# One transfer for the norm weights and the first input block, and the first block's weight split on VectorE

## The chip, the cores and the metric

The kernel runs on all eight cores of one Trainium2 chip as a single program without exchange between the cores: core c computes 64 of the 512 output rows. The metric is the device time of the slowest core in microseconds. The kernel before takes 365.79 us (median of 3 runs, 365.36 to 365.81).

## What is computed

One layer of a hybrid trunk for 512 tokens of width 1024, all in float32. Cut to what matters here:

```python
hn = rms_norm(h, norm_mix[i])                 # x * rsqrt(mean(x*x) + eps) * norm_mix
proj = hn @ w_in[i]
gq, gk, gv, glr, gog, aq, ak, av = jnp.split(proj, SPLIT_POINTS, axis=-1)
o_gla = gla_group(gq, gk, gv, glr, ...)       # gated linear attention
o_att = band_attention(aq, ak, av, rel_bias[i])
h = h + jnp.concatenate([o_gla, o_att], axis=-1) @ w_out[i]
h = h + peer_ffn(rms_norm(h, norm_ffn[i]), ...)   # 16 of 16384 expert rows for each of 8 heads
gate = jax.nn.sigmoid(rms_norm(h, norm_ple[i]) @ w_ple_gate[i])
h = h + (p[i] @ w_ple[i]) * gate
return rms_norm(h, final_norm)
```

Four norm weights of length 1024 (norm_mix, norm_ffn, norm_ple, final_norm) are used along the way; the change is about how they reach the core.

## The kernel before

Every core reads all tokens up to and including its own chunk, padded in front with zeros. The work is written out by hand for five engines, each with its own list of instructions; semaphores order them. TensorE multiplies float32 as two rounded parts: a matrix m is split into a high part (a rounded copy, type fp32r) and a low part (m minus the high part), and a product is three passes, high by high, low by high and high by low. The factor of the RMS norm that depends on the token is applied after the product, so x only has to be multiplied by norm_mix before the split.

The first product is the one that this change touches. It computes six 128 by 512 outputs (the keys of both attention kinds) over a contraction of 1024, in eight blocks d of 128. The names:

- `first` in HBM holds for each block d and each of the 128 partitions a row of 1280 numbers: 512 of x transposed, then 768 of weights (three units of 256 columns). `F`, on the page `x_t_first_weights`, is its copy in SBUF; the SyncE queue loads it block by block (L355), each block with its own semaphore `s_first[d]`. After block 0 the same queue loads `gain_t`, on the page `gains_t` (L357): the four norm weights, transposed to 32 numbers for each partition.
- ScalarE makes for each block `XH`, `xg_t_high`: x times norm_mix, rounded (L855), and then `FH`, `first_high`: the rounded weights, 768 numbers for each partition (L856). Ahead of block 0 it waits for the norm weights.
- VectorE makes for each block `FL`, `first_low`: weights minus `FH` (L1077), and `XL`, `xg_t_low` (L1080).
- GpSimd makes for each block `XO`, the core's own 64 columns of x times norm_ffn (L442), needed much later.
- TensorE first runs four matmuls on ones (L526) and then three passes of six matmuls for each block (L536): `FH` by `XH`, `FL` by `XH`, `FH` by `XL`, 144 matmuls in all. The first of them waits for `s_hi0` (FH) and `s_xh` (XH). After them come a small matmul group that spreads the token factors (L544) and the other projections.

Later stages: attention, output projection, the search for experts, and from then on 64 gathers of expert rows by indirect transfers that GpSimd issues (L468), with VectorE's dot products and TensorE's accumulation (L765), and the last product with the gate.

```python
for d in range(ND):
    act.wait_ge(s_first[d], 16)
    A(XH[:, d, :], XT[:, d, :], ACT.Copy, scale=gain_t[:, G_MIX + d:G_MIX + d + 1]).then_inc(s_xh, 1)
    A(FH[:, :, d, :], F[:, d, SEQ:FIRST_W].rearrange("p (u n) -> p u n", u=len(FIRST)), ACT.Copy).then_inc(s_hi0, 1)
```

## Time and profile before

| | |
|---|---|
| median of 3 runs | 365.79 us |
| the profiled execution, its own time | 365.92 us |
| its span on the slowest core (core 4) | 364.1 us |
| spans of the eight cores | 359.1 to 364.1 us |
| busy on core 4: TensorE, VectorE, ScalarE, GpSimd | 300.8, 244.1, 125.2, 99.7 us |
| read from HBM by core 4 | 103.96 MB |

The profile shows one execution; its page is of the core that took longest. The span runs from the first to the last instruction of a core; the execution's own time is 1.8 us longer than the span of core 4. All times below are from a core's span start. PE is TensorE, DVE VectorE, ACT ScalarE, POOL GpSimd, SPq the queue of transfers that SyncE issues. In a timeline row stand start, duration, engine, line, operation, output and inputs with their sizes, the number of instructions that were merged, and in brackets how long the engine had been idle before and what ended that.

### The profile page before, as it was taken

The numbers are of one execution on the slowest core, as the hardware profiler recorded it, in microseconds if no ns is written. First come the engines' busy times: TensorE is split into PE (matmuls) and PEld (weight loads), VectorE is DVE, ScalarE is ACT, GpSimd is POOL, SyncE is SP. The second block draws the span as 40 slices with busy tenths as digits, with TensorE's granted clock in tenths as the row PEclk, the third lists the DMA queues.
The fourth block names the chain that finished last, engine by engine and source line by source line (L and its number), as shares of the span: only waits on it lengthen the run. The fifth ranks groups of instructions, "written<-read, shape, count | busy, mean of one in ns | idle before, by whom it ended". The sixth has DMA issues, their size and how long they took to land.

```text
span 364.1 us, 4363 instructions; the slowest of 8 cores (359.1 to 364.1 us)
## 1 busy us (share of the span) xinstructions
PE 300.8 (83%) x1472; PEld 205.8 (57%) x1472; DVE 244.1 (67%) x684; ACT 125.2 (34%) x244; POOL 99.7 (27%) x104
## 2 busy tenths in 40 slices
PE   4999999999999999995568994679966776666794
PEld 2788899979899998832123651234722321222284
DVE  0773179899647739566875548884868867887515
ACT  3675078733745434210310000422002113430163
POOL 3420007600000003254334233234332352325004
PEclk9699999999999999999999999989997899999997
DMA  7999567173999997999999999999999999999500
GB/s 172 313 344 325 175 244 237 70 303 117 287 301 338 332 371 252 352 313 329 347 343 332 347 324 346 343 335 332 330 332 347 338 328 347 332 342 328 202 2 29
DMA packets 17397, 104.50 MB, mean 287 GB/s; under 512 B 2400, under 2 KB 3552, under 8 KB 6112
## 3 DMA queue, kind: packets, MB, share of 16 engines
q0 software_dynamic: 9504, 67.11, 54.3%
q1 hardware_dynamic: 7872, 37.12, 30.5%
q8 instruction: 12, 0.20, 0.2%
q14 instruction: 9, 0.07, 0.1%
HBM read 103.96 MB, written 0.26 MB: 286 GB/s over the span
## 4 chain that ended last, share of the span: by engine, by line
PE 40%; DMA 30%; DVE 19%; ACT 6%; issue 4%; DVEq 0%; SPq 0%; POOLq 0%; ACTq 0%
DMA expert_row<-uv,expert 28%; PE bank L536 10%; DVE expert_row L1381 6%; PE bank L765 5%; PE bank L609 3%; PE bank L508 2%; DVE diag L1386 2%; PE bank L509 2%; PE bank L717 2%; PE bank L620 2%; DVE hit L1359 2%; DMA gains_t<-gains_t 2%; PE bank L519 2%; DVE w_low L1054 2%; PE bank L496 1%
## 5 line engine op out<-in xcount | busy, mean ns | idle before, releaser
L765 PE MATMUL bank<-expert_row,diag 128*128 128x512 f32 x256 | 127.4, 632 | 50.2 <-DVE diag L1386 50.0
L765 PEld LDWEIGHTS bank<-expert_row,diag 128*128 128x128 f32 x256 | 46.4, 197 | 122.6 <-issue 121.2
L468 POOL DMA_INDIRECT expert_row<-uv,expert x62 | 67.6, 1091 | 129.7 <-PE bank L765 108.1
L1381 DVE SCALAR_TENSOR_TENSOR expert_row<-expert_row,xf 128x1024 f32<-128x1024 f32 x64 | 78.2, 1221 | 27.8 <-DMA expert_row<-uv,expert 27.5
L1003 ACT ACTIVATE gelu<-acts 128x1 f32<-128x1 f32 x64 | 13.0, 203 | 150.3 <-DVE expert_row L1381 150.1
L1386 DVE TENSOR_SCALAR diag<-dup,gelu,gate 128x128 f32<-128x128 f32 x64 | 26.6, 415 | 27.4 <-ACT gelu L1003 26.4
L1054 DVE TENSOR_TENSOR w_low<-w_raw,w_high 128x2048 fp32r<-128x2048 f32 x13 | 30.1, 2315 | 9.6 <-ACT w_high L825 9.6
L825 ACT ACTIVATE w_high<-w_raw 128x2048 fp32r<-128x2048 f32 x13 | 24.6, 1909 | 7.2 <-DMA w_raw<-weights 5.8
L717 PEld LDWEIGHTS bank<-h_gained_t,w_raw 128*128 128x128 f32 x192 | 22.9, 192 | 3.8 <-issue 3.8
L717 PE MATMUL bank<-h_gained_t,w_raw 128*128 128x64 f32 x192 | 22.6, 272 | 0.0
L508 PE MATMUL bank<-w_high,own_split 128*128 128x256 f32 x88 | 22.1, 287 | 0.3 <-DVE w_low L1054 0.2
L509 PE MATMUL bank<-w_low,own_split 128*128 128x256 f32 x88 | 21.5, 283 | 0.0
L496 PE MATMUL bank<-w_high,xg_t_high 128*128 128x256 f32 x64 | 18.3, 286 | 0.0
L446 POOL TENSOR_SCALAR bias<-valid,bias_far 128x320 f32<-128x320 f32 x4 | 9.3, 2319 | 32.6 <-DMA bias<-bias_near 32.6
L497 PE MATMUL bank<-w_low,xg_t_high 128*128 128x256 f32 x64 | 18.1, 283 | 0.0
L498 PE MATMUL bank<-w_high,xg_t_low 128*128 128x256 f32 x64 | 18.1, 283 | 0.0
L508 PEld LDWEIGHTS bank<-w_high,own_split 128*128 128x128 f32 x88 | 16.6, 189 | 1.1 <-DVE w_low L1054 0.7
L536 PE MATMUL bank<-xg_t_high,first_high 128*128 128x512 f32 x48 | 13.6, 423 | 3.9 <-ACT first_high L856 3.9
L509 PEld LDWEIGHTS bank<-w_low,own_split 128*128 128x128 f32 x88 | 16.5, 188 | 0.0
L452 POOL COPY x_own_t<-x_own_t_in 128x512 f32<-128x512 f32 x1 | 0.6, 611 | 57.5 <-PE bank L509 57.5
L1077 DVE TENSOR_TENSOR first_low<-x_t_first_weights,first_high 128x768 fp32r<-128x768 f32 x8 | 7.7, 958 | 11.6 <-ACT first_high L856 11.6
L609 PE MATMUL bank<-gla_scores_t,x_rows 128*128 128x256 f32 x64 | 15.3, 384 | 0.0
(225 smaller groups left out, 482.9 us busy)
## 6 DMA issues: line engine op xcount, KB each, us to landing
w_raw<-weights SPq DMA_DIRECT2D x25, 1024.0 KB, 13.5
x_t_first_weights<-first SPq DMA_DIRECT2D x8, 640.0 KB, 12.5
x_rows<-x SPq DMA_DIRECT2D x4, 512.0 KB, 18.7
w_ple<-w_ple SPq DMA_DIRECT2D x2, 512.0 KB, 9.4
keys_t<-keys_t SPq DMA_DIRECT2D x1, 1024.0 KB, 6.8
expert_row<-uv,expert POOLq DMA_INDIRECT x62, 13.2
bias<-bias_near SPq DMA_DIRECT2D x1, 384.0 KB, 4.1
valid<-valid SPq DMA_DIRECT2D x1, 256.0 KB, 17.0
```

What stands on the lines that cost most here:

```text
L468: nc.gpsimd.indirect_dma_start(row[j % RING][:], None, ins["uv"], bass.IndirectOffsetOnAxis(ap=expert[:, j:j + 1], axis=0)).then_inc(s_row ...
L496: mm(o, XH[:, d, tok[t]], wh[s][:, d, :], start=(d == 0), stop=False)
L508: mm(o, split[:, d, :], wh[n][:, d, :], start=(opens and d == which[0]), stop=False)
L509: last = mm(o, split[:, d, :], wl[n][:, d, :], start=False, stop=(ends and d == which[-1]))
L536: last = mm(ps.at(name)[:], (FH if u_high else FL)[:, u, d, col], x[:, d, :], start=(d == 0 and made is s_hi0), stop=(d == ND - 1 and made ...
L609: last = mm(ps.at(("ax", d))[:, 0:UC], XR[t][:, d * P:(d + 1) * P], AT[:, :, t * CHUNK:(t + 1) * CHUNK], start=(t == 0), stop=(t == NT - 1))
L717: last = mm(ps.at(name)[:, side * CHUNK:(side + 1) * CHUNK], raw[n][:, d, side * DK:(side + 1) * DK], HT[:, d, :], start=(d == 0), stop=(d ...
L765: last = mm(acc[half][:], diag[j % DIAGS][:], row[j % RING][:, D + half * SEQ:D + (half + 1) * SEQ], start=False, stop=(j == PAIRS - 1))
L825: A(wh[n][:], raw[n][:], ACT.Copy).then_inc(s_hi, 1)
L1054: V_.tensor_tensor(wl[n][:], raw[n][:], wh[n][:].bitcast(F32), ALU.subtract).then_inc(s_lo, 1)
L1381: V_.scalar_tensor_tensor(out=u, in0=u, scalar=1.0, in1=XF[:], op0=ALU.mult, op1=ALU.mult, accum_out=acts[:, j:j + 1]).then_inc(s_dot, 1)
L1386: V_.tensor_scalar(diag[j % DIAGS][:], dup[:], gel[:, j:j + 1], gate[:, j:j + 1], ALU.mult, ALU.mult)\
```

## The change

The four norm weights are put in front of block 0 in HBM, so that each partition's row of `first` begins with 32 more numbers, and one transfer brings them with block 0 into a tile of its own, `F0` (`gains_x_t_first_weights`). It lies on space that only later tiles use. The separate transfer is gone. VectorE makes `FH` of block 0, with a semaphore of its own, and copies the norm weights out of `F0` into `gain_t`; ScalarE reads its factors for `XH` from `F0` directly. Where other engines used to wait for the landing of the norm weights, they now wait for that copy. Before the first use of the space by `squares`, ScalarE waits for the readers of `F0`.

```diff
+    F0 = at("gains_x_t_first_weights", [P, 4 * ND + FIRST_W], cursor[0])
...
+    def x_t(d):
+        return F0[:, 4 * ND:4 * ND + SEQ] if d == 0 else F[:, d, 0:SEQ]
+
+    def first_weights(d):
+        return (F0[:, 4 * ND + SEQ:] if d == 0 else F[:, d, SEQ:FIRST_W]).rearrange("p (u n) -> p u n", u=len(FIRST))
+
+    def first_high(d):
+        return (s_hi0, d) if d else (s_hi00, 1)
...
-            for d in range(ND):
-                sp.dma_start(F[:, d, :], ins["first"][:, d * FIRST_W:(d + 1) * FIRST_W]).then_inc(s_first[d], 16)
-                if d == 0:
-                    sp.dma_start(gain_t[:], ins["gains_t"]).then_inc(s_gain, 16)
+            sp.dma_start(F0[:], ins["first"][:, 0:4 * ND + FIRST_W]).then_inc(s_first[0], 16)
+            for d in range(1, ND):
+                sp.dma_start(F[:, d, :], ins["first"][:, 4 * ND + d * FIRST_W:4 * ND + (d + 1) * FIRST_W]).then_inc(s_first[d], 16)
...
-            pool.wait_ge(s_gain, 16)
+            pool.wait_ge(s_gain, 1)
...
-                    pe.wait_ge(made, d + 1)
                     if made is s_hi0:
+                        pe.wait_ge(*first_high(d))
                         pe.wait_ge(s_xh, d + 1)
+                    else:
+                        pe.wait_ge(made, d + 1)
...
-            act.wait_ge(s_gain, 16)
             for d in range(ND):
                 act.wait_ge(s_first[d], 16)
-                A(XH[:, d, :], XT[:, d, :], ACT.Copy, scale=gain_t[:, G_MIX + d:G_MIX + d + 1]).then_inc(s_xh, 1)
-                A(FH[:, :, d, :], F[:, d, SEQ:FIRST_W].rearrange("p (u n) -> p u n", u=len(FIRST)), ACT.Copy).then_inc(s_hi0, 1)
+                A(XH[:, d, :], x_t(d), ACT.Copy, scale=F0[:, G_MIX + d:G_MIX + d + 1]).then_inc(s_xh, 1)
+                if d:
+                    A(FH[:, :, d, :], first_weights(d), ACT.Copy).then_inc(s_hi0, 1)
+            act.wait_ge(s_gain, 1)
...
+                else:
+                    act.wait_ge(s_xl, 1)
+                    act.wait_ge(s_xo, 1)
                 A(squares[:], XR[t][:], ACT.Square, accum_out=ssq[:, t:t + 1]).then_inc(s_ssq, 1)
...
-            dve.wait_ge(s_gain, 16)
+            dve.wait_ge(s_first[0], 16)
+            V_.tensor_copy(FH[:, :, 0, :], first_weights(0)).then_inc(s_hi00, 1)
+            V_.tensor_copy(gain_t[:], F0[:, 0:4 * ND]).then_inc(s_gain, 1)
+            dve.wait_ge(s_gain, 1)
             for d in range(ND):
-                dve.wait_ge(s_hi0, d + 1)
+                dve.wait_ge(*first_high(d))
```

ScalarE's list at its start, before the change, with what each instruction waits for (`first_loaded0` is the landing of block 0, `gains_t_loaded` that of the norm weights):

```order
L851 ACTIVATE table_probe<-eps 128x1 [waits dve_consts]
L855 ACTIVATE xg_t_high<-x_t_first_weights,gains_t 128x512 [waits first_loaded0,gains_t_loaded]
L856 ACTIVATE first_high<-x_t_first_weights 128x3x256
L855 ACTIVATE xg_t_high<-x_t_first_weights,gains_t 128x512 [waits first_loaded1]
L856 ACTIVATE first_high<-x_t_first_weights 128x3x256
```

and with the change (the lines are some ten further down):

```order
L861 ACTIVATE table_probe<-eps 128x1 [waits dve_consts]
L864 ACTIVATE xg_t_high<-gains_x_t_first_weights 128x512 [waits first_loaded0]
L864 ACTIVATE xg_t_high<-x_t_first_weights,gains_x_t_first_weights 128x512 [waits first_loaded1]
L866 ACTIVATE first_high<-x_t_first_weights 128x3x256
L864 ACTIVATE xg_t_high<-x_t_first_weights,gains_x_t_first_weights 128x512 [waits first_loaded2]
```

The rounded weights of block 0 have left this list, and its first instruction waits for one landing instead of two. VectorE's list at its start, before the change:

```order
L1072 MEMSET eps 128x1
L1077 TENSOR_TENSOR first_low<-x_t_first_weights,first_high 128x3x256 [waits first_high,gains_t_loaded]
L1080 SCALAR_TENSOR_TENSOR xg_t_low<-x_t_first_weights,gains_t,xg_t_high 128x512 [waits xg_t_high_made]
L1077 TENSOR_TENSOR first_low<-x_t_first_weights,first_high 128x3x256 [waits first_high]
L1080 SCALAR_TENSOR_TENSOR xg_t_low<-x_t_first_weights,gains_t,xg_t_high 128x512 [waits xg_t_high_made]
```

and with the change:

```order
L1086 MEMSET eps 128x1
L1089 CAST first_high<-gains_x_t_first_weights 128x3x256 [waits first_loaded0]
L1090 COPY gains_t<-gains_x_t_first_weights 128x32
L1094 TENSOR_TENSOR first_low<-gains_x_t_first_weights,first_high 128x3x256 [waits first_high_block0,gains_t_loaded]
L1097 SCALAR_TENSOR_TENSOR xg_t_low<-gains_x_t_first_weights,gains_t,xg_t_high 128x512 [waits xg_t_high_made]
L1094 TENSOR_TENSOR first_low<-x_t_first_weights,first_high 128x3x256 [waits first_high]
```

Two instructions stand ahead of what VectorE did first: the rounding of block 0's weights, which waits for the landing alone, and the copy of the norm weights, whose semaphore now stands for the norm weights everywhere else.

## Rows read from the trace of the kernel before

**Rows 1.** Cores: span and mean granted TensorE clock, slowest and fastest core.
```profile
core 4: 364.1 us, clock 0.966
core 5: 359.1 us, clock 0.975
```

**Rows 2.** Chain of waits in order of time, core 4: start, duration, what.
```profile
1.25 6.40 DMA gains_t<-gains_t
7.67 0.72 ACT xg_t_high L855
8.39 0.74 ACT first_high L856
9.18 35.82 PE bank L536 x144
```

**Rows 3.** Tile x_t_first_weights, core 4: its eight transfers, time from issue to landing.
```profile
DMA to landing us min/median/max: 6.6/12.5/17.2
```

**Rows 4.** Timeline of core 4, blocks 0 and 1 on GpSimd, ScalarE and VectorE.
```profile
7.73 0.46 POOL L442 TENSOR_SCALAR x_own_gained_t<-x_t_first_weights,gains_t 128x64 f32<-128x64 f32 x1 [3.85 <-DMA gains_t<-gains_t]
8.30 0.83 ACT L856 ACTIVATE first_high<-x_t_first_weights 128x768 fp32r<-128x768 f32 x1
9.23 0.96 DVE L1077 TENSOR_TENSOR first_low<-x_t_first_weights,first_high 128x768 fp32r<-128x768 f32 x1 [7.76 <-ACT first_high L856]
...
10.33 0.72 ACT L855 ACTIVATE xg_t_high<-x_t_first_weights,gains_t 128x512 fp32r<-128x512 f32 x1 [1.21 <-DMA x_t_first_weights<-first]
...
11.81 0.96 DVE L1077 TENSOR_TENSOR first_low<-x_t_first_weights,first_high 128x768 fp32r<-128x768 f32 x1 [0.96 <-ACT first_high L856]
```

**Rows 5.** Timeline of core 4, TensorE: the first passes of six matmuls.
```profile
9.18 2.93 PE L536 MATMUL bank<-xg_t_high,first_high 128*128 128x512 f32 x6 [3.93 <-ACT first_high L856]
11.90 2.77 PE L536 MATMUL bank<-xg_t_high,first_low 128*128 128x512 f32 x6
...
16.25 1.54 PE L536 MATMUL bank<-xg_t_high,first_high 128*128 128x512 f32 x6
17.63 1.52 PE L536 MATMUL bank<-xg_t_high,first_low 128*128 128x512 f32 x6
```

**Rows 6.** Groups by shape, VectorE: count, then busy us and mean ns of one.
```profile
L1077 DVE TENSOR_TENSOR first_low<-x_t_first_weights,first_high 128x768 fp32r<-128x768 f32 x8 | 7.7, 958 | 11.6 <-ACT first_high L856 11.6
...
L1083 DVE CAST own_split<-xg_t_low 128x512 fp32r<-128x512 f32 x1 | 0.4, 427 | 0.0
...
L1172 DVE CAST causal<-causal_f 128x64 int32<-128x64 f32 x1 | 0.1, 130 | 0.0
```

**Rows 7.** Windows of core 4: length, PE busy, granted clock, DMA share, GB/s.
```profile
5.30:9.20 3.90, 0.02 (x1) 0.91 0.97 219
9.20:15.00 5.80, 5.80 (x14) 0.50 1.03 302
```

**Rows 8.** Timelines of TensorE on cores 2, 5 (two rows) and 6 (two rows).
```profile
8.33 2.93 PE L536 MATMUL bank<-xg_t_high,first_high 128*128 128x512 f32 x6 [3.04 <-ACT first_high L856]
...
6.71 2.93 PE L536 MATMUL bank<-xg_t_high,first_high 128*128 128x512 f32 x6 [1.42 <-ACT first_high L856]
9.44 1.65 PE L536 MATMUL bank<-xg_t_high,first_low 128*128 128x512 f32 x6
...
9.69 2.93 PE L536 MATMUL bank<-xg_t_high,first_high 128*128 128x512 f32 x6 [4.40 <-ACT first_high L856]
12.42 2.34 PE L536 MATMUL bank<-xg_t_high,first_low 128*128 128x512 f32 x6
```

**Rows 9.** Timelines of cores 4 and 5: token factors on TensorE, first gather.
```profile
44.83 1.05 PE L544 MATMUL bank<-rstd_diag,ones 128*128 128x128 f32 x8
139.06 1.22 POOL L468 DMA_INDIRECT expert_row<-uv,expert  x1 [11.02 <-DVE expert L1319]
...
40.84 1.05 PE L544 MATMUL bank<-rstd_diag,ones 128*128 128x128 f32 x8
135.07 1.22 POOL L468 DMA_INDIRECT expert_row<-uv,expert  x1 [11.01 <-DVE expert L1319]
```

More of the change, by code:

```diff
@@ L180, in build @@
     F = at("x_t_first_weights", [P, ND, FIRST_W], a + 32 * KB)
-    XT = F[:, :, 0:SEQ]
     AXG = at("gla_mixed_x_t", [P, ND, GLA_HEADS, CHUNK], a)
@@ L287, in build @@
         [sem(f"x_loaded{t}") for t in range(NT)], sem("gains_t_loaded"), sem("rank_loaded"), sem("small_loaded")
-    s_hi0, s_lo0 = sem("first_high"), sem("first_low")
+    s_hi00, s_hi0, s_lo0 = sem("first_high_block0"), sem("first_high"), sem("first_low")
     s_bias, s_xi, s_keys, s_emb, s_pt_in = sem("bias_loaded"), sem("x_own_loaded"), sem("keys_loaded"), \
@@ L437, in _ @@
                            allow_small_or_imprecise_dtypes=True).then_inc(s_iota, 1)
-            pool.wait_ge(s_gain, 16)
+            pool.wait_ge(s_gain, 1)
             for d in range(ND):
                 pool.wait_ge(s_first[d], 16)
-                nc.gpsimd.tensor_scalar(XO[:, d, :], XT[:, d, OWN:SEQ], gain_t[:, G_FFN + d:G_FFN + d + 1], None, ALU.mult)\
+                nc.gpsimd.tensor_scalar(XO[:, d, :], x_t(d)[:, OWN:SEQ], gain_t[:, G_FFN + d:G_FFN + d + 1], None, ALU.mult)\
                     .then_inc(s_xo, 1)
@@ L1072, in _ @@
             V_.memset(eps[:], EPS).then_inc(s_dconst, 1)
-            dve.wait_ge(s_gain, 16)
+            dve.wait_ge(s_first[0], 16)
+            V_.tensor_copy(FH[:, :, 0, :], first_weights(0)).then_inc(s_hi00, 1)
+            V_.tensor_copy(gain_t[:], F0[:, 0:4 * ND]).then_inc(s_gain, 1)
+            dve.wait_ge(s_gain, 1)
             for d in range(ND):
-                dve.wait_ge(s_hi0, d + 1)
-                V_.tensor_tensor(FL[:, :, d, :], F[:, d, SEQ:FIRST_W].rearrange("p (u n) -> p u n", u=len(FIRST)),
+                dve.wait_ge(*first_high(d))
+                V_.tensor_tensor(FL[:, :, d, :], first_weights(d),
                                  FH[:, :, d, :].bitcast(F32), ALU.subtract).then_inc(s_lo0, 1)
                 dve.wait_ge(s_xh, d + 1)
-                V_.scalar_tensor_tensor(out=XL[:, d, :], in0=XT[:, d, :], scalar=gain_t[:, G_MIX + d:G_MIX + d + 1],
+                V_.scalar_tensor_tensor(out=XL[:, d, :], in0=x_t(d), scalar=gain_t[:, G_MIX + d:G_MIX + d + 1],
                                         in1=XH[:, d, :].bitcast(F32), op0=ALU.mult, op1=ALU.subtract).then_inc(s_xl, 1)
@@ L1459 @@
 _SHAPES = {
-    "x": (SEQ, D), "first": (P, ND * FIRST_W), "valid": (1, SEQ), "weights": (N_UNITS, P, ND * UC), "w_rank": (P, ND * RANK),
+    "x": (SEQ, D), "first": (P, 4 * ND + ND * FIRST_W), "valid": (1, SEQ), "weights": (N_UNITS, P, ND * UC), "w_rank": (P, ND * RANK),
     "gate_w2": (P, QK_W), "gate_b": (P, NP), "head_norm": (P, 1), "bias_near": (P, HP, NEAR), "bias_far": (P, HP),
-    "gains_t": (P, 4 * ND), "x_own_t": (P, ND * CHUNK), "keys_t": (P, 2 * PH * NKEYS),
+    "x_own_t": (P, ND * CHUNK), "keys_t": (P, 2 * PH * NKEYS),
     "uv": (N_EXPERTS, 2 * D), "p_t": (P, KE * CHUNK), "w_ple": (P, KE * D),
@@ L1504 @@
         "bias_far": by_pair(np.repeat(table[:, 2 * REL_CLIP:], CHUNK, axis=1)).reshape(P, HP),
-        "gains_t": np.concatenate([np.asarray(g).reshape(ND, P).T for g in (norm_mix, norm_ffn, norm_ple, final_norm)],
-                                  axis=1),
         "keys_t": np.ascontiguousarray(np.asarray(peer_subkeys)[0].reshape(2 * PH, NKEYS, DK).transpose(2, 0, 1))
@@ L1512 @@
     seq, emb = np.asarray(x)[0], np.asarray(p)[0, 0]
+    gains_t = np.concatenate([np.asarray(g).reshape(ND, P).T for g in (norm_mix, norm_ffn, norm_ple, final_norm)], axis=1)
     first = [weights[n].reshape(P, ND, UC) for n in FIRST]
@@ L1523 @@
             "x": mine,
-            "first": np.concatenate([rows(mine.T)] + first, axis=2).reshape(P, ND * FIRST_W),
+            "first": np.concatenate([gains_t, np.concatenate([rows(mine.T)] + first, axis=2).reshape(P, ND * FIRST_W)], axis=1),
             "x_own_t": np.ascontiguousarray(rows(mine[OWN:].T)).reshape(P, ND * CHUNK),
```

## The prediction

> **What bounds the kernel now.** I began with the cores [rows 1]: the time is that of the slowest core, core 4, whose span of 364.1 us belongs to an execution of 365.92 us; the fastest core needs 359.1. So something sets cores 5 us apart although all do the same work. Next I followed the chain of waits from its start [rows 2]. It begins with a transfer: the norm weights, issued at 1.25 us, land at 7.65. Then ScalarE makes the high part of x at 7.67 and the high part of the weights, and at 9.18 TensorE starts a row of 144 matmuls that ends at 45.0 without a gap. The reader is to see that between 7.65 and 9.18 two ScalarE instructions stand one behind the other, while VectorE has nothing to do: its first low part at 9.23 follows 7.76 us of idle time [rows 4].
>
> Then I asked whether an earlier first matmul would reach the end. The cores answer that themselves, because they start at different times. Core 5 starts its matmuls at 6.71, core 4 at 9.18 [rows 5, 8]. From the token factors (L544) to the first gather of experts, core 4 takes 139.06 - 44.83 = 94.23 us and core 5 takes 135.07 - 40.84 = 94.23 us [rows 9]. So no landing that keeps its own time decides anything in this stretch: a core that is earlier at L544 is earlier by the same amount at the first gather. From there to the end core 4 takes 364.1 - 139.06 = 225.0 us and core 5 takes 359.1 - 135.07 = 224.0. The gathers vary by about 1 us, but they keep most of an early start. I count a shift of the first matmul in full.
>
> **The change, part by part.**
>
> *Landing.* Block 0 is issued at 0.80 us, and the quickest of the eight block transfers takes 6.6 us [rows 3]; that is block 0, for ScalarE, which also waits for the norm weights, starts right behind these at 7.67 [rows 2]. So block 0 is there at about 7.4 and the norm weights at 7.65, and 0.2 to 0.25 us of waiting is for the second transfer alone. The merged transfer carries 16 KB more than block 0 did; at the 219 GB/s of that stretch [rows 7] that is 0.07 us. I take a landing at 7.52, 0.13 earlier than 7.65. Ends: 0.25, if the extra bytes cost nothing, and -0.1, if the transfer's longer rows cost as much again as what the second transfer costs now.
>
> The Trainium skill (DMA: Bandwidth & Descriptors, how a descriptor splits into AXI transactions) has a rule against this: reads go in pieces that start at multiples of 256 bytes, and a row that starts between them pays for bytes that it does not use. The change puts 128 bytes in front, so half of the rows of every block start between such multiples. By that rule I estimate some 4% more for block 0 and 1 to 2% for the others, or about 0.1 to 0.2 us less gain in all; no row of this trace has a transfer that starts so, and the sum goes without it.
>
> *From landing to the first matmul.* Before: 9.18 - 7.65 = 1.53 us, made of 0.02 until ScalarE starts, 0.63 until its second instruction starts at 8.30, 0.83 for that, and 0.05 until TensorE [rows 2, 4, 5]. After: two engines work side by side. ScalarE's branch is 0.02 + 0.72 + 0.05 = 0.79. VectorE's branch is the new cast of 768 numbers, for which no row stands. Its bounds: the two casts of 512 numbers that the trace has take 0.43 (one shown [rows 6]), and in proportion 768 take 0.64; VectorE's subtraction over the same 768 numbers takes 0.958. The fast casts read and write in the same pattern, while the new one reads one stretch of 768 and writes three of 256, as the subtraction does. By layout and count that is the nearest row, so I take 0.96. With 0.05 for the start (ScalarE needs 0.02 after a landing, GpSimd 0.08 [rows 2, 4]) and 0.05 until TensorE, the branch is 1.06 and comes last. Saved here: 1.53 - 1.06 = 0.47, or 0.74 with the quick cast, where ScalarE is last.
>
> The Trainium skill (VectorE: DVE Perf Modes, what auto-detection actually checks) speaks to this choice: a copy runs at two numbers a cycle only if the outermost counts of source and destination are both even or equal, and 768 and 3 are neither. By that rule the cast keeps the slow rate and the sum stays as it is; without it 0.27 us more would be saved.
>
> *What follows on VectorE.* The copy of 32 norm weights costs about 0.13, as the cast of 64 numbers does [rows 6]. The first low part then starts 1.2 after the landing and ends at about 9.7; the low part of x at about 10.5. Block 1's low part starts only at 11.81 after 0.96 idle [rows 4], so VectorE is back in step by then. TensorE, starting at 8.58, needs the first low part after one pass, at 11.3 at the present pace (2.72 from start to start [rows 5]); even at the full pace of 1.38 it would be 9.96. So these cost nothing. If that cover went, each tenth later on VectorE would be a tenth on TensorE.
>
> *Block 1 and later.* ScalarE starts block 1 at 10.33, when it lands [rows 4], and TensorE comes to it at 16.25 [rows 5], in future 0.6 sooner: over 3 us of cover for its chain of 0.72, 0.83 and 0.96. SyncE issues one transfer less, so blocks 1 to 7 are issued 0.46 earlier; but the DMA engines are full from 5.3 to 15 (shares 0.97 and 1.03 [rows 7]), so they land no sooner. Gain and cost zero. GpSimd's first product waits for VectorE's copy, 1.2 after the landing instead of 0.08; its results are wanted tens of microseconds later. The new waits ahead of `squares` were met long before.
>
> *Sum.* 0.13 + 0.47 = 0.60 us earlier at TensorE: 8.58 for 9.18. Against the profiled execution that gives 365.92 - 0.60 = 365.32; this execution lies 0.13 above the median of the runs, so the forecast is 365.79 - 0.60 = 365.2 us. A measurement of this kernel can tell about 0.2%, 0.73 us, from no change; the forecast lies just inside that.
>
> **Rivals.**
>
> *The quick cast.* If 0.64 us or less holds, ScalarE's 0.72 is last: 0.13 + 0.74 = 0.87 us, 364.9. For it: both casts in the trace are quick. Against it: the layout. Chance 0.23.
>
> *The slow clock keeps the gain.* On core 4 TensorE runs at a granted clock of 0.50 (1.2 GHz) from 9.2 to 15 [rows 7]; a pass takes 2.72 there from start to start, 0.45 for one matmul, and 1.38 or 0.23 later [rows 5]. If the rise to full clock keeps its moment while the first matmul comes 0.60 earlier, 1.3 more matmuls run at the slow rate, each saves only its 0.23, and the gain is 0.3: 365.5. For it: core 4 begins at 9.18 and is slow until 15, core 5 begins at 6.71 and has a quick second pass at 9.44, core 6 begins at 9.69 and speeds up within its second pass at 12.42 [rows 8], so the rise does not follow the first matmul at a fixed distance. Against it: it keeps no fixed moment either, so over executions a shift should carry in full. Chance 0.17; the same scatter may also add 0.4 us either way (two matmuls at 0.2) to every case.
>
> *Slower: the merged transfer lands late.* It lands when the last of its pieces does. The same transfers let cores 2, 4 and 6 begin at 8.33, 9.18 and 9.69 [rows 5, 8], a spread of 1.36 us without any change of the program; and the rows in HBM are now laid out differently. Should the slow cores' landing move by more than 0.60, the gain is gone; at 1.36 the result is 365.2 + 1.36 = 366.6. Against it: only 16 KB are added, and as many are taken from the transfer behind. Chance 0.08.
>
> That the change doesn't do what it says, so that TensorE still waits 1.5 us after the landing, is left with 0.02.
>
> **How the numbers follow.** The forecast has 0.50, the quick cast 0.23, the clock 0.17, the late landing 0.08, the rest 0.02. The forecast's own range, with landing 0.25 to -0.1 and the clock's 0.4, is 364.7 to 365.8. The range over the cases goes from the quick cast with some luck, 364.3, to part of the way into the late landing, 366.1. Faster by over 0.2% (below 365.06): nearly half of the forecast's chance, most of the quick cast's: 0.41. Slower (above 366.52): 0.05 of the late landing and a little scatter: 0.07. The rest, 0.52, is the same.
>
> **What would show it.** Right: on the slow cores the first matmul stands about 1.06 us behind the landing of block 0 instead of 1.53 behind that of the norm weights; the line L1089 on VectorE takes 0.96 us and is what TensorE waited for; L544 to the first gather stays at 94.2 us. A cast at 0.56 to 0.64 and ScalarE as the releaser would be the quick cast. More matmuls at the slow rate than 14 on the slowest core would be the clock. A first transfer that takes over 7.3 us to land on several slow cores would be the late landing. The prediction is wrong if the first matmul comes 0.6 us earlier and L544 does not on an average of the cores, or if the stretch from L544 to the gather grows.

## The result, and the profile after

The changed kernel takes 364.31 us (median of 11 runs), the kernel before 365.36 us (364.07 to 365.81, 11 runs). The ratio is 0.9968, 95% interval 0.9956 to 0.9980: 1.17 us faster, with 0.7 to 1.6 inside the interval. (One of the 11 runs, 382.38 us, fell in the chip's slower state and is left out of the ratio, which is why this is a little more than the difference of the medians.) The forecast was 0.60. A second comparison on another occasion gave 0.9972 (0.9958 to 0.9987).

The cores of the profiled execution, with span and mean granted clock, answer to [rows 1]:

```profile
core 0: 360.6 us, clock 0.984
core 1: 362.8 us, clock 0.968
core 2: 361.8 us, clock 0.969
core 3: 362.7 us, clock 0.980
core 4: 360.0 us, clock 0.984
core 5: 362.5 us, clock 0.979
core 6: 360.8 us, clock 0.967
core 7: 362.0 us, clock 0.982
```

Core 1 is last now. Its chain of waits (start, duration, what) answers to [rows 2]:

```profile
0.80 5.85 DMA gains_x_t_first_weights<-first
6.65 0.02 issue
6.67 0.96 DVE first_high L1089
7.64 0.04 issue
```

One transfer, one instruction, then TensorE. The timeline of the same core shows what lies beside it, and answers to [rows 4]:

```profile
6.67 0.72 ACT L864 ACTIVATE xg_t_high<-gains_x_t_first_weights 128x512 fp32r<-128x512 f32 x1 [4.38 <-DMA gains_x_t_first_weights<-first]
6.67 0.95 DVE L1089 CAST first_high<-gains_x_t_first_weights 128x768 fp32r<-128x768 f32 x1 [5.20 <-DMA gains_x_t_first_weights<-first]
7.54 0.17 DVE L1090 COPY gains_t<-gains_x_t_first_weights 128x32 f32<-128x32 f32 x1
...
7.75 0.96 DVE L1094 TENSOR_TENSOR first_low<-gains_x_t_first_weights,first_high 128x768 fp32r<-128x768 f32 x1
7.81 1.22 POOL L450 TENSOR_SCALAR x_own_gained_t<-gains_x_t_first_weights,gains_t 128x64 f32<-128x64 f32 x1 [3.93 <-DVE gains_t L1090]
8.62 0.81 DVE L1097 SCALAR_TENSOR_TENSOR xg_t_low<-gains_x_t_first_weights,gains_t,xg_t_high 128x512 fp32r<-128x512 f32 x1
9.58 0.72 ACT L864 ACTIVATE xg_t_high<-x_t_first_weights,gains_x_t_first_weights 128x512 fp32r<-128x512 f32 x1 [2.18 <-DMA x_t_first_weights<-first]
```

Both engines start at 6.67, the cast takes 0.95 us and ends last. TensorE's timelines on core 1 (four rows) and core 2 (two rows) answer to [rows 5, 8]:

```profile
7.68 2.54 PE L546 MATMUL bank<-xg_t_high,first_high 128*128 128x512 f32 x6 [2.59 <-DVE first_high L1089]
10.02 2.27 PE L546 MATMUL bank<-xg_t_high,first_low 128*128 128x512 f32 x6
12.13 1.52 PE L546 MATMUL bank<-xg_t_low,first_high 128*128 128x512 f32 x6
13.49 1.52 PE L546 MATMUL bank<-xg_t_high,first_high 128*128 128x512 f32 x6
...
6.43 1.66 PE L546 MATMUL bank<-xg_t_high,first_high 128*128 128x512 f32 x6 [1.25 <-DVE first_high L1089]
7.92 1.52 PE L546 MATMUL bank<-xg_t_high,first_low 128*128 128x512 f32 x6
```

Core 2 runs at full pace from the first pass. Next come core 1's windows (as [rows 7]: length, then the busy time of PE, PEld, DVE, ACT and POOL with the number of instructions, granted clock, DMA share, GB/s; PEld is TensorE loading weights), and its token factors and first gather (as [rows 9]):

```profile
5.30:9.20 3.90, 1.52 (x5) 1.17 (x6) 2.49 (x4) 0.72 (x1) 1.22 (x1) 0.87 0.94 248
9.20:15.00 5.80, 5.80 (x22) 4.72 (x21) 3.60 (x5) 4.23 (x6) 1.74 (x3) 0.79 0.99 312
```

```profile
42.05 1.05 PE L554 MATMUL bank<-rstd_diag,ones 128*128 128x128 f32 x8
```

```profile
136.26 1.22 POOL L476 DMA_INDIRECT expert_row<-uv,expert  x1 [11.02 <-DVE expert L1336]
```

136.26 - 42.05 = 94.21 us, against 94.23 before: nothing was lost in between (94.2 on seven of the cores, 94.59 on core 3).

The last core alone hides the main point. So I read off all eight timelines when ScalarE starts block 0, which is the moment at which everything it needs has landed: block 0 and, where they come by a transfer of their own, the norm weights (us, cores 0 to 7):

| | 0 | 1 | 2 | 3 | 4 | 5 | 6 | 7 | mean | mean of the four latest |
|---|---|---|---|---|---|---|---|---|---|---|
| before | 7.83 | 5.40 | 6.83 | 5.18 | 7.67 | 5.21 | 8.19 | 5.30 | 6.45 | 7.63 |
| after | 5.26 | 6.67 | 5.42 | 6.55 | 5.08 | 6.88 | 6.25 | 5.28 | 5.92 | 6.59 |

The lag from there to the first matmul fell from 1.51 to 1.01 us on every core. But the start itself came 0.53 us earlier on the mean, and 1.04 on the late cores. The experiments are mostly about that half.

The prediction asked for the token factors (L544) on an average of the cores: they stand at 42.81 us before and at 41.08 after, 1.73 us earlier. Of this the first matmul makes 1.03; the other 0.70 is 3.5 fewer matmuls at the slow rate in this one profile. From the first gather to the end the cores need 225.3 us on the mean before, 226.3 in this profile of the changed kernel and 225.0 in the one of after_again: that stretch scatters by as much as the whole gain, so what a single profile shows at L544 can't be read as time.

### The profile page after: what moved, and what is told of

Its sections match the earlier page's. It is cut to its first block, busy times and chain, and to the rows that moved or that the text cites. A ratio compares the mean times of both kernels' runs of the same rounds, so it can differ in the third digit from the quotient of the medians.

```text
span 362.8 us, 4364 instructions; the slowest of 8 cores (360.0 to 362.8 us)
## 1 busy us (share of the span) xinstructions
PE 301.6 (83%) x1472; PEld 205.1 (57%) x1472; DVE 246.1 (68%) x686; ACT 124.5 (34%) x243; POOL 100.5 (28%) x104
## 4 chain that ended last, share of the span: by engine, by line
PE 40%; DMA 24%; DVE 24%; ACT 6%; issue 4%; POOL 1%; DVEq 0%; ACTq 0%; POOLq 0%
DMA expert_row<-uv,expert 20%; PE bank L546 10%; PE bank L775 8%; DVE expert_row L1398 6%; PE bank L727 4%; PE bank L619 3%; DMA expert_row<-uv,last_expert_parts 3%; DVE w_low L1068 2%; DVE diag L1403 2%; PE bank L516 2%; PE bank L517 2%; PE bank L630 2%; DVE hit L1376 2%; DMA gains_x_t_first_weights<-first 2%; PE bank L527 1%
## 5 line engine op out<-in xcount | busy, mean ns | idle before, releaser
L775 PE MATMUL bank<-expert_row,diag 128*128 128x512 f32 x256 | 129.8, 640 | 49.4 <-DVE diag L1403 48.3
L476 POOL DMA_INDIRECT expert_row<-uv,expert x62 | 69.5, 1121 | 128.8 <-PE bank L775 106.2
L843 ACT ACTIVATE w_high<-w_raw,gains_t 128x256 fp32r<-128x256 f32 x32 | 13.5, 492 | 0.0
```

The costliest lines, as they stand in the source:

```text
L476: nc.gpsimd.indirect_dma_start(row[j % RING][:], None, ins["uv"], bass.IndirectOffsetOnAxis(ap=expert[:, j:j + 1], axis=0)).then_inc(s_row ...
L775: last = mm(acc[half][:], diag[j % DIAGS][:], row[j % RING][:, D + half * SEQ:D + (half + 1) * SEQ], start=False, stop=(j == PAIRS - 1))
```

## The experiments

"Start" is the start of ScalarE on block 0, "late" the mean of the four latest cores. "Slow" is the mean number of first-product matmuls at the slow rate (what their starts lie apart beyond 0.227 us, divided by 0.2). These three come from one profile each. "Span" is the mean over all cores and all runs compared, less the same for the kernel before in the same comparison (361.6 to 365.5 us); each difference has a standard error of 0.12 to 0.26; for the first comparison (a dash) it is not on record. The ratio is to the kernel before. Transfers and row distance (bytes from one partition's row of `first` in HBM to the next) are those of block 0 and the norm weights.

| kernel | transfers, row distance | ratio (95%) | span | start | late | slow |
|---|---|---|---|---|---|---|
| before | 2, 40960 | 1 | 0 | 6.45 | 7.63 | 11.0 |
| after | 1, 41088 | 0.9968 (0.9956-0.9980) | - | 5.92 | 6.59 | 7.5 |
| after_again | 1, 41088 | 0.9972 (0.9958-0.9987) | -0.76 | 5.85 | 6.50 | 6.6 |
| merge_only | 1, 41088 | 0.9996 (0.9978-1.0013) | -0.12 | 5.84 | 6.29 | 7.3 |
| merge_again | 1, 41088 | 0.9986 (0.9970-1.0002) | -0.32 | 6.14 | 6.80 | 7.7 |
| pitch_only | 2, 41088 | 0.9983 (0.9963-1.0003) | +0.18 | 5.92 | 6.46 | 10.6 |
| rows_again | 2, 41088 | 1.0000 (0.9977-1.0023) | +0.02 | 5.91 | 6.43 | 8.2 |
| cast_only | 2, 40960 | 0.9983 (0.9965-1.0001) | -0.61 | 6.47 | 7.64 | 9.4 |
| cast_pitch | 2, 41088 | 0.9953 (0.9929-0.9977) | -1.19 | 6.03 | 6.95 | 7.3 |
| split_cast | 1, 41088 | 0.9966 (0.9951-0.9982) | -1.04 | 5.98 | 6.71 | 10.3 |
| even_pitch | 1, 45056 | 0.9964 (0.9945-0.9984) | -0.92 | 6.08 | 6.98 | 8.5 |
| far_pitch | 1, 57344 | 0.9968 (0.9956-0.9980) | -1.14 | 5.90 | 6.69 | 7.6 |
| after_warm3 | 1, 41088 | 0.9977 (0.9963-0.9991) | -0.73 | 5.77 | 6.31 | 9.2 |
| moved | 2, 40960 | 0.9999 (0.9984-1.0014) | -0.13 | 6.69 | 7.47 | 8.4 |
| wide_pitch | 2, 81920 | 0.9990 (0.9970-1.0010) | -0.63 | 6.31 | 7.41 | 6.7 |
| block_rows | 2, 5120 | 1.0006 (0.9990-1.0022) | -0.01 | 6.33 | 7.01 | 12.1 |
| before_warm8 | 2, 40960 | 0.9961 (0.9946-0.9976) | -0.81 | 6.64 | 7.77 | 0.8 |
| after_warm6 | 1, 41088 | 0.9924 (0.9904-0.9944) | -1.76 | 5.81 | 6.48 | 1.7 |
| split_warm6 | 1, 41088 | 0.9962 (0.9940-0.9983) | -0.86 | 5.89 | 6.50 | 1.6 |
| block_cast_warm6 | 2, 5120 | 0.9940 (0.9925-0.9954) | -1.74 | 6.28 | 6.63 | 0.9 |

### The parts by themselves: merge_only, cast_only, split_cast

merge_only is the change with the weights' high part left to ScalarE:

```diff
-                if d:
-                    A(FH[:, :, d, :], first_weights(d), ACT.Copy).then_inc(s_hi0, 1)
+                A(FH[:, :, d, :], first_weights(d), ACT.Copy).then_inc(s_hi0 if d else s_hi00, 1)
...
-            V_.tensor_copy(FH[:, :, 0, :], first_weights(0)).then_inc(s_hi00, 1)
```

> The merged transfer alone: the norm weights come in front of block 0 in one transfer, but ScalarE makes the high part of block 0's weights behind that of x, as in the kernel before. If only the two shifts of the forecast work (0.13 us from the landing, 0.5 from the cast), the first matmul stands about 1.51 us behind the landing and the time is 0.1 to 0.2 us below the kernel before: not to be told from it. If the merged transfer itself lands sooner on the slow cores, the first matmuls of the eight cores are earlier on the mean by 0.5 us or more and the time is 0.5 us or more below. If the clock is what gives the rest, the number of matmuls at the slow rate stays near that of before (mean 9.8 of the first ones per core), since the idle time behind the warm-up matmuls hardly shrinks.

cast_only is the kernel before with VectorE's cast alone:

```diff
+            dve.wait_ge(s_first[0], 16)
+            V_.tensor_copy(FH[:, :, 0, :], F[:, 0, SEQ:FIRST_W].rearrange("p (u n) -> p u n", u=len(FIRST))).then_inc(s_hi00, 1)
```

> The cast on VectorE alone: two transfers as in the kernel before, but VectorE makes the high part of block 0's weights as soon as block 0 lands, while ScalarE still waits for the norm weights. The norm weights land 0.2 us behind block 0, so ScalarE ends 0.74 us behind them and VectorE 0.95 behind block 0, which is at nearly the same moment: the first matmul 0.79 to 0.85 us behind the norm weights instead of 1.53, so 0.7 us earlier. By the shift alone 0.7 us below the kernel before, as much as or more than the whole change by its terms. If the landing of the merged transfer is what gave the rest, this one stays at 0.7 and the merged one alone gains 0.5; if the clock gives it, this one gains 1.0 or more.

split_cast is the change with that cast in two parts, 512 numbers and 256:

```diff
-            V_.tensor_copy(FH[:, :, 0, :], first_weights(0)).then_inc(s_hi00, 1)
+            for units in (slice(0, 2), slice(2, 3)):
+                V_.tensor_copy(FH[:, units, 0, :], first_weights(0)[:, units, :]).then_inc(s_hi00, 1)
```

> The change with the cast cut in two: two of the three units in one instruction, the third in another, so that the outermost counts of source and destination are even or equal. If a copy runs at two numbers a cycle under that rule, the two take 0.43 and about 0.29 us and overlap a little, both are done 0.65 us behind the landing, ScalarE's 0.72 becomes last, and the first matmul stands 0.8 us behind the landing instead of 1.01: 0.2 us below the changed kernel, 1.2 to 1.4 below the kernel before. If the three stretches of the destination were not the reason for 0.95 us, the two casts take 0.95 or more together and nothing is gained.

Measured: the merging alone brings nothing that can be told from zero. The cast alone brings 0.6 us of mean span; the interval of its ratio just reaches 1. In the same comparison split_cast, which has the merging too, is at -1.04 where merge_only is at -0.12, so that with the longer rows a cast on VectorE (there in two parts) is worth 0.9 us. cast_only also prices the second transfer, for there VectorE starts when block 0 is in, ScalarE when the norm weights are. From its timeline on core 2:

```profile
8.10 0.95 DVE L1081 CAST first_high<-x_t_first_weights 128x768 fp32r<-128x768 f32 x1 [6.62 <-DMA x_t_first_weights<-first]
8.27 0.72 ACT L860 ACTIVATE xg_t_high<-x_t_first_weights,gains_t 128x512 fp32r<-128x512 f32 x1 [5.98 <-DMA gains_t<-gains_t]
9.14 1.19 PE L541 MATMUL bank<-xg_t_high,first_high 128*128 128x512 f32 x2 [3.84 <-DVE first_high L1081]
```

The second landing is 0.17 us behind (0.17 to 0.19 on all eight cores). And here it is off the path: the cast, which needs no norm weights, ends at 9.05, ScalarE at 8.99. In split_cast, core 6, the two parts together take 0.63 us instead of 0.95, and ScalarE is what TensorE waits for:

```profile
7.09 0.63 DVE L1090 CAST first_high<-gains_x_t_first_weights 128x512 fp32r<-128x512 f32 x2 [5.62 <-DMA gains_x_t_first_weights<-first]
7.09 0.72 ACT L864 ACTIVATE xg_t_high<-gains_x_t_first_weights 128x512 fp32r<-128x512 f32 x1 [4.79 <-DMA gains_x_t_first_weights<-first]
...
7.95 2.47 PE L546 MATMUL bank<-xg_t_high,first_high 128*128 128x512 f32 x5 [2.65 <-ACT xg_t_high L864]
```

The lag is 0.87 us instead of 1.01 on every core. That the time shows the 0.14 can't be told.

### Rows or merging: pitch_only, even_pitch, far_pitch, cast_pitch

The merging also makes a row of `first` in HBM 128 bytes longer. pitch_only does that alone:

```diff
-    "first": (P, ND * FIRST_W)
+    "first": (P, ND * FIRST_W + 4 * ND)
```

> The kernel before with its two transfers; only the rows of `first` in HBM are 32 numbers longer (41088 bytes from row to row instead of 40960, a multiple of 4096), the extra numbers are never read. What is disputed is why the merged transfer let ScalarE start earlier in the profiles (mean over the cores 5.9 us for 6.45, latest core 6.9 for 8.2). Theory of the layout (rows that are multiples of 4096 bytes apart collide): ScalarE starts as in the merged kernels, mean 5.9, latest core at most 7.1; if such a gain carries, the mean span of the cores falls by 0.3 to 0.5 us from 361.6. Theory of the merging (one transfer fewer to wait for): nothing changes, mean 6.45, latest core about 8.2, mean span 361.6 within 0.2. Theory of scatter (profiles of single executions differ, the merging is worth little): a start anywhere in between and a mean span within 0.2 of 361.6.

even_pitch and far_pitch lengthen the changed kernel's rows:

```diff
-    "first": (P, 4 * ND + ND * FIRST_W)
+    "first": (P, 11264)
...
+    "first": (P, 14336)
```

> The changed kernel with zeros behind each row of `first` in HBM, so that the rows lie 45056 bytes apart, a multiple of 4096 like the 40960 of the kernel before; the zeros are never read. Layout: ScalarE starts as in the kernel before, mean 6.45, latest core about 8.2, and the mean span rises from the 360.6 us of the changed kernel to about 361. Merging: as in the changed kernel, mean 5.9, latest core at most 7.1, mean span 360.6 within 0.2.

> The changed kernel with the rows of `first` 57344 bytes apart, 7 times 8192, as the 40960 of the kernel before are 5 times 8192; the zeros behind each row are never read. The runs so far: rows 40960 apart let ScalarE start on the latest core at 8.2 to 8.3 us, rows 41088 apart at 6.6 to 7.1, with one transfer or with two, and rows 45056 apart (11 times 4096) at 7.5. Theory of the layout: the latest core at 8.0 or later, mean 6.4 to 6.6, as in the kernel before although the transfers are merged. Theory that the lengthening by 128 bytes only happened to coincide with quicker landings: at most 7.1, mean 5.9.

cast_pitch is the edits of cast_only and pitch_only together.

> The kernel before with two transfers, rows 41088 bytes apart, and VectorE making block 0's high part: all of the change but the merging. If the merging itself is worth nothing: ScalarE starts at 5.9 on the mean and at most 7.1, the first product is 0.87 us behind that, and the time is that of the changed kernel or 0.1 less (ratio 0.997, mean span 1.0 us below the kernel before). If the merging carries what the sum of the single edits lacks (cast alone 0.6, rows alone 0.0 to 0.2 of 1.0 to 1.2): only 0.6 to 0.8 us below the kernel before.

Measured: with two transfers and the longer rows, ScalarE starts at 5.92, late cores 6.46, just as in the merged kernels. The theory of the merging, the prediction's, fails: the early start comes with the rows. The simple theory of the layout fails too, for rows 57344 apart start at 5.90 and 6.69. And cast_pitch, the change without its merging, is as fast as the change or faster. Its timeline on core 0 shows that the second transfer is not always cheap:

```profile
5.98 0.95 DVE L1081 CAST first_high<-x_t_first_weights 128x768 fp32r<-128x768 f32 x1 [4.51 <-DMA x_t_first_weights<-first]
...
7.05 0.72 ACT L860 ACTIVATE xg_t_high<-x_t_first_weights,gains_t 128x512 fp32r<-128x512 f32 x1 [4.76 <-DMA gains_t<-gains_t]
...
7.92 1.97 PE L541 MATMUL bank<-xg_t_high,first_high 128*128 128x512 f32 x6 [2.62 <-ACT xg_t_high L860]
```

Block 0 is in at 5.96, the norm weights 1.07 us later, and TensorE waits for ScalarE, not for the cast. On the four late cores of that profile the norm weights land 0.62 to 1.07 us behind block 0.

### Place or distance: moved, wide_pitch, block_rows

moved begins the same rows 128 bytes later, wide_pitch doubles their distance, block_rows puts a block in one piece:

```diff
+            flat_first = ins["first"].rearrange("p n -> (p n)")[4 * ND:4 * ND + P * ND * FIRST_W].rearrange("(p n) -> p n", p=P)
...
+    "first": (P, 2 * ND * FIRST_W)
...
+                sp.dma_start(F[:, d, :], ins["first"][d * P:(d + 1) * P, :]).then_inc(s_first[d], 16)
```

> The kernel before with two transfers and rows 40960 bytes apart; only all of `first` begins 128 bytes later in its HBM tensor, which is one row longer. If the distance of the rows makes the late cores late: late four at 7.6 to 7.8 us, latest about 8.2, time as the kernel before within 0.2%. If the place at which rows begin does it: late four at 6.3 to 7.0, ratio 0.998 to 0.9995.

> The kernel before with two transfers and rows 81920 bytes apart, twice 40960; what lies between is never read. If a distance of 40960 or its multiple collides: late four at 7.6 us or later. If only 40960 itself, or the rows lying without a gap: late four at 6.3 to 7.0.

> The kernel before with two transfers; the rows of one block lie one behind the other in HBM, 5120 bytes apart, so that a block is one piece of 655 KB. If the distance of rows decides: late four at 6.3 to 7.0 or earlier, ratio 0.998 to 0.9995. If the late cores are late for another reason, such as the neighbour core reading the same HBM: late four at 7.6 or later, as the kernel before.

Measured: moved keeps the late cores late (7.47), twice the distance does too (7.41), 5120 less (7.01). In the five profiles at 40960 or 81920 the four late cores start at 7.41 to 7.77; in all others at 7.01 or earlier. The kernels ran on several chips, but the difference is there on one and the same chip too (cast_only 7.64 beside merge_only 6.29, before_warm8 7.77 beside pitch_only 6.46).

The start does not tell which of the two transfers was late, though. For moved, core 3, the time from issue to landing of block 0 (issued at 0.80) and of the norm weights (at 1.25), and ScalarE's start:

```profile
DMA to landing us min/median/max: 5.9/12.9/18.2
DMA to landing us min/median/max: 6.4/6.4/6.4
7.72 0.72 ACT L856 ACTIVATE xg_t_high<-x_t_first_weights,gains_t 128x512 fp32r<-128x512 f32 x1 [5.43 <-DMA gains_t<-gains_t]
```

Block 0 (the quickest of its eight transfers) is in at 6.7, the norm weights at 7.7. The landing of block 0 alone, as the mean of the four latest cores:

| | row distance | block 0 lands | norm weights behind it |
|---|---|---|---|
| before, cast_only | 40960 | 7.42, 7.43 | 0.17 to 0.22 |
| before_warm8 | 40960 | 7.49 | 0.17 to 0.51 |
| moved | 40960, begun 128 bytes later | 6.68 | 0.19 to 1.02 |
| wide_pitch | 81920 | 6.98 | 0.18 to 0.95 |
| pitch_only, rows_again, cast_pitch | 41088 | 6.22, 6.09, 6.09 | 0.17 to 1.07 |
| block_rows, block_cast_warm6 | 5120 | 6.26, 5.85 | 0.35 to 1.46 |

So block 0 came in earlier under every change of its rows, by 0.74 us when they only begin 128 bytes later; in moved and wide_pitch part of that, in block_rows more, goes to norm weights that land far behind. Neither the place nor the distance alone decides when both are in. Why stays open; moved and wide_pitch are one profile each. block_rows gained nothing in time, with a mean start, 6.33, that is hardly below 6.45. Nor does the time follow the start in wide_pitch: its late cores are late, it has neither cast nor merging, and its mean span is 0.63 below, as much as cast_only's. A difference of that size does not name its cause by itself.

### The clock: after_warm3, before_warm8, after_warm6, split_warm6, block_cast_warm6

Each changes the number of matmuls on ones ahead of the first product: to three or six in the changed kernel, to eight in the kernel before. split_warm6 has six and the edit of split_cast, block_cast_warm6 six and the edits of block_rows and cast_only. For six:

```diff
-WARM = 4
+WARM = 6
```

> The changed kernel with three matmuls on ones ahead of the first product instead of four, so that TensorE is idle 2.6 us ahead of it, as long as in the kernel before, though the first product starts as early as in the changed kernel. If half of the gain came from the clock (a shorter idle stretch, fewer slow matmuls): 10 to 12 slow matmuls instead of 7.5 and 0.4 to 0.7 us slower than the changed kernel, ratio to the kernel before 0.998 to 0.9985. If the clock took no part: as the changed kernel, ratio 0.997.

> The kernel before, with eight matmuls on ones ahead of the first product instead of four; transfers and splits untouched. Theory of the clock (what TensorE loses is that its clock falls to half in the idle stretch of 2.7 us on the mean, 11 matmuls' worth at 0.2 us each): the first product starts where it did or up to 0.3 later on the earliest cores, at most 2 slow matmuls, L544 some 1.7 us earlier on the mean, and 363.6 to 364.0 us. Theory that only the start of the first product counts: no gain, 365.5, or some tenths slower.

> The change with six warm-up matmuls instead of four, which end near 6.2 to 7.1 us instead of 5.2, so that TensorE is idle for at most about 1 us before block 0. Theory of the clock: the granted clock, once raised by the warm-up, does not fall again before the first product; the number of slow matmuls goes from a mean of 6 towards 0 to 3 on every core and the time falls by another 0.5 to 1 us, to 362.8 to 363.8. Theory of the shift alone: the number of slow matmuls scatters as before and the time is that of the changed kernel within 0.3 us, or later where the warm-up still runs when block 0 is ready.

> The changed kernel with block 0's cast in two parts (512 numbers, then 256) and six matmuls on ones ahead of the first product instead of four. If the two gains add: the first product 0.87 us behind the landing instead of 1.01 to 1.14, TensorE idle about 0.2 us ahead of it, at most two matmuls at the slow rate, mean span 0.15 below the 359.84 of six matmuls alone, and 362.7 us. If with the clock up the first product is bound by the landing of block 0 alone, the same 0.15; if the matmuls on ones now end after the landing and the cast, no gain over 362.9.

> Two transfers, blocks in one piece as in block_rows, VectorE making block 0's high part, and six matmuls on ones: the change without its merging, with the clock kept up. If the rows of a block land as early as in the merged kernels and the clock stays up: at most 2 slow matmuls and 362.5 to 363.5 us, 2 to 3 below the kernel before, as six matmuls on ones with the changed kernel (ratio 0.992). If late transfers of later weights hold it back, as in two of the runs on the slower chip: ratio 0.995 to 0.997 and a stretch from L544 to the first gather above 94.3 us on several cores.

Measured: with three, TensorE idles 2.3 us on the mean instead of 1.6 to 1.7; the mean span is -0.73, for -0.76 of the change in the same comparison. So there is no sign that the clock doubled the gain; 0.2 us of it would not be seen. But a clock that is up from the start is worth about as much as the change: 0.9924 in after_warm6, where split_cast in the same comparison has 0.9966. after_warm6 on core 7, timeline and windows:

```profile
1.52 4.69 PE L534 MATMUL bank<-ones 128*128 128x256 f32 x12 [1.52 <-DVE eps L1086]
7.91 1.66 PE L546 MATMUL bank<-xg_t_high,first_high 128*128 128x512 f32 x6 [1.71 <-DVE first_high L1089]
9.41 1.54 PE L546 MATMUL bank<-xg_t_high,first_low 128*128 128x512 f32 x6
```

```profile
5.30:9.20 3.90, 2.19 (x10) 1.51 (x10) 2.26 (x4) 0.72 (x1) 1.16 (x1) 1.00 0.97 255
9.20:15.00 5.80, 5.80 (x27) 4.80 (x26) 3.82 (x5) 4.23 (x6) 1.85 (x4) 1.00 0.98 307
```

The granted clock is 1.00 (2.4 GHz) in both, where core 1 of the change has 0.87 and 0.79. With six, the last matmuls on ones start 0.22 us apart on this core, the earlier ones 0.43; with four, all start 0.43 apart or more on every core of the kernel before, that is at half clock (1.2 GHz). It takes 362.91 us beside 365.55 for the kernel before, the fastest measured. The kernel before gains 1.4 us from eight such matmuls without any other edit. split_warm6 gained only 1.4 us, no more than split_cast (-0.86 and -1.04 of mean span), in a comparison in which the kernel before takes 367.86 us; there later weights arrive late. Its timelines on core 7 and core 3 (one row each):

```profile
105.27 1.91 ACT L835 ACTIVATE w_high<-w_raw 128x2048 fp32r<-128x2048 f32 x1 [5.74 <-DMA w_raw<-weights]
...
103.04 1.91 ACT L835 ACTIVATE w_high<-w_raw 128x2048 fp32r<-128x2048 f32 x1 [3.81 <-DMA w_raw<-weights]
```

Core 3 has its usual 94.2 us from the token factors to the first gather, core 7 97.3. block_cast_warm6, where the kernel before takes 369.33 us, gained 2.2; two of its cores have 94.7 and 95.7 in that stretch.

### How far an earlier landing carries: rows_again, merge_again, after_again

Single edits once more, and the change itself beside cast_pitch and after_warm3.

> The changed kernel itself, beside the three others on the same chip, for the mean span over the cores and a second profile. By all theories: ScalarE starts at 5.8 to 6.0 us on the mean, 7.1 at most, the first product 1.01 behind it. Sum of the single edits: mean span 0.6 to 0.7 below the kernel before. If the edits help each other by way of the clock or of the slowest core: 0.9 to 1.1 below.

> pitch_only once more: the kernel before, with rows of `first` 41088 bytes apart and nothing else. If the earlier landing carries in full: ScalarE starts at 5.9 us on the mean and at 7.1 at most, mean span 0.4 to 0.5 below the kernel before, ratio 0.9985. If it is given back by other work unless the cast comes earlier too: the same start, mean span within 0.2 of the kernel before, ratio 0.9995.

> merge_only once more: the norm weights in front of block 0 in one transfer, both splits left to ScalarE. If landings carry in full: as rows_again plus the 0.1 us that the second transfer costs (0.18 of waiting, less 0.07 for its bytes), mean span 0.5 to 0.6 below, ratio 0.9985. If they are given back: mean span within 0.2 of the kernel before.

Measured: the early start is there again (5.91 in rows_again, 5.85 in after_again; 6.14 in merge_again, whose core 2 starts at 7.58), but the mean span of rows_again is the kernel before's. Four runs without VectorE's cast and with rows of 41088 have a mean ratio of 0.9991, 0.3 us; the seven that have the cast and longer rows (after, after_again, cast_pitch, split_cast, even_pitch, far_pitch, after_warm3) 0.9967, 1.2 us; the cast alone 0.9983, 0.6 us. 0.6 and 0.3 make 0.9 of the 1.2, within what the single ratios leave open (0.4 to 0.9 us either way). So the rows alone carry something between nothing and the 0.5 us that the profile shows, and the cast, with the longer rows, 0.9 us (1.2 less 0.3), more than its half microsecond at the first matmul; why isn't shown.

## Why the prediction was wrong

**From landing to the first matmul: right.** 1.53 to 1.06 was forecast, 1.51 to 1.01 came, on every core; the cast took 0.95 us for the 0.96 assumed and was the releaser (what TensorE waited for last). The quick cast (0.87 us gained in all) did not hold. The Trainium skill's rule (VectorE: DVE Perf Modes, what auto-detection actually checks) agrees with the runs: the outermost counts 768 and 3 gave 0.95 us, and split into 512 and 256 the same numbers took 0.63. cast_only, which has this step alone, gained 0.6 us, with 0 to 1.3 inside the interval of its ratio: in keeping with a step that carries in full.

**Landing: the step that failed.** The term of the sum that was mis-sized is the landing, 0.13 us. I took a landing 0.13 us earlier, 0.25 at best, from the price of the second transfer. That price was about right for the kernel before (0.18 to 0.22 us of waiting on its eight cores, less the 0.07 for the bytes), but it is not what moved the landing: ScalarE's start came 0.53 us earlier on the mean, 1.04 on the late cores, and pitch_only got the same start without merging. The measured 364.31 us lies within the range only because its low end, 364.3, was put there for the quick cast, which did not come: that is luck. The upper end of 0.25 for the landing came of reading the change as a change in the number of transfers. The longer rows of the new layout were entered only as a loss, in the lower end of -0.1 and in the rival of the late landing. The spread between cores [rows 5, 8] stood there as a sign that landings depend on something other than the bytes, and I used it only against the change. Since the cast does not wait for the norm weights, the second transfer is nearly off the path once VectorE casts in cast_only, where it lands 0.17 to 0.19 us behind; in cast_pitch, where it lands up to 1.07 behind, it is on the path of the late cores.

**The 256-byte rule.** The Trainium skill (DMA: Bandwidth & Descriptors, how a descriptor splits into AXI transactions) would have it 0.1 to 0.2 us slower, by my estimate. That estimate was too large as it stood: 2.5 of the 4% for block 0 are the 128 bytes themselves, which the sum had already. These runs show no such loss: rows of which half start at odd multiples of 128 bytes came in earlier, and moved, in which all rows do, has block 0 in at 6.68 on the late cores, for 7.42. With the gaps between the layouts as large as they are, a loss of 0.1 could still be hidden in them.

**The slow clock keeps the gain: not shown.** The changed kernel had fewer slow matmuls, not more: 7.5 and 6.6 in two profiles, for 11.0; so the clock may have added to the gain instead. after_warm3 moved the idle time back and the span by 0.03 us only. The scatter of two matmuls that I allowed is too small: cores of one profile have 1 to 15.

**The late landing: the opposite came.** The rest of the sum held. VectorE, ScalarE and GpSimd kept their cover, and L544 to the first gather stayed at 94.2 us on seven cores. Block 1 did land sooner, which I had ruled out (8.67 us on the mean for 9.62); it is behind the same cover and costs nothing either way.

**What stays open.** The sum of the two steps as the profile shows them, 0.50 + 0.53 = 1.03 us, fits the 1.17 us (0.7 to 1.6) and the second comparison, 1.0 us. But the rows by themselves did not show their half in the time, and the cast with the longer rows shows more than its own. So the size of the landing was wrong, and this is read from the profiles; that it is what the time gained beyond 0.60 us is argued, not shown. Whether the start that came earlier is given back later, and what the cast changes about that, the runs don't tell. A merged transfer with rows left 40960 apart was not run.

## What to carry to other kernels

A diff that merges two transfers also moves the rows of the larger one: vary the row distance alone before the gain is put down to the merging. Read the start of the first stage on all cores, not on the slowest alone, and where it waits for two transfers read the landing of each. When an engine idles in front of its first long product, price its clock apart from the wait: here two more dummy matmuls were worth as much again as the change in one comparison (0.9924 for 0.9966), and nothing that can be told in another (split_warm6).

## What was not expected of the hardware

- In all 20 profiles the four late cores are one of each pair 0/1, 2/3, 4/5, 6/7 (0, 2, 4, 6 in the kernel before; 1, 3, 5, 6 in the changed one), and which one varies from run to run. The early four start at 5.1 to 5.9 us on their mean, the late four at 6.3 to 7.8. Within a pair the starts lie 0.3 to 2.9 us apart. The two cores of a pair seem to be served one behind the other; this was not tried by itself.
- The distance of rows in HBM, 40960 or 41088 bytes, moved the landing of a 655 KB transfer by 1.2 to 1.3 us on the late cores (7.42 in the kernel before; 6.22, 6.09 and 6.09 in pitch_only, rows_again and cast_pitch); in the one profile of moved, rows that begin 128 bytes later moved it by 0.74.
- A second transfer of 16 KB issued right behind a large one cost 0.17 to 0.22 us of waiting in the kernel before and in cast_only, with rows 40960 apart. In cast_pitch, with rows 41088 apart, it landed 0.62 to 1.07 us behind block 0 on the late cores (7.05 against 5.98 on core 0): block 0 got in early, the small transfer did not. In pitch_only, with the same two transfers, it landed 0.18 to 0.33 behind.
- A clock that had risen before a stretch of 1.7 us idle was still at its upper level after it (after_warm6, core 7), and in before_warm8 after one of 2.6 us (core 2). On core 1 of the changed kernel it had risen at 4.75 us, was still up after 2.6 us idle, and fell to half at 8.17, half a microsecond into the first product.
- With four matmuls on ones the clock had mostly not risen at all: in the kernel before only core 4 has a clock record ahead of the first product (up at 5.06 us, half at 8.48, up at 15.30); on the other seven the first record of full clock stands at 9.65 to 14.12 us, behind the first product's start, and their matmuls start 0.43 us apart until then. The clock column does not show that: where no record lies ahead of a window it reads 1.00 (core 5, 6.70 to 8.00 us).
